# Rows of a weight unit interleaved in HBM across the DMA engines

## What was changed

The host writes the 128 rows of each unit in another order: row 8e + j of a unit, of which j runs over the eight rows of a group and e over the sixteen groups, lies at place 16j + e. The transfer's source is then read through a pattern of three dimensions (e, j, the row), so that each row arrives in the same partition as before. The destination, the bytes and the order of the units are as they were. The kr unit, the activations and the expert tables keep their layout.

```diff
+ENGINES = 16
...
+        def rows_of(t):
+            return t[:]
+
+        def in_stream(n):
+            return a["stream"][n].rearrange("j e c -> e j c")
...
-            sp.dma_start(ring[0][:], a["stream"][0]).then_inc(s_land[0], 16)
+            sp.dma_start(rows_of(ring[0]), in_stream(0)).then_inc(s_land[0], 16)
...
-                    sp.dma_start(unit_slot(u)[:], a["stream"][n]).then_inc(s_land[HOME[u]], 16)
+                    sp.dma_start(rows_of(unit_slot(u)), in_stream(n)).then_inc(s_land[HOME[u]], 16)
...
-            units.append(stages[stage][b * per + p])
+            units.append(stages[stage][b * per + p].reshape(ENGINES, P // ENGINES, SW).transpose(1, 0, 2))
```

## The program it belongs to

```python
h = layer_norm(x, ln_in_g, ln_in_b)
# hybrid_mixer
z = h @ w_in
attn = chunk_causal_attention(q, k, v).reshape(Bsz, S, N_HEADS * V_HEAD)
y = jax.nn.gelu(s5_ssm(u_ssm, lam_re, lam_im, log_dt, b_re, b_im, c_re, c_im, d_skip))
ssm = y * jax.nn.sigmoid(y @ w_glu)
merged = jax.nn.sigmoid(g_attn) * (attn @ w_proj_attn) + jax.nn.sigmoid(g_ssm) * (ssm @ w_proj_ssm)
y = merged @ w_out
h = layer_norm(ALPHA * h + y, ln_mix_g, ln_mix_b)
# peer_ffn: 8 heads, 16 experts for each head and token
q = (h @ w_pq).reshape(Bsz, S, PEER_HEADS, 2, PEER_KEY_HALF)
u = u_tab[et]
act = jax.nn.gelu(jnp.einsum('td,tkd->tk', xt, u))
y = jnp.einsum('tk,tkd->td', gt * act, v_tab[et])
h = layer_norm(ALPHA * h + y, ln_ffn_g, ln_ffn_b)
```

## Where the time went without the edit

| of the kernel before | value |
|---|---|
| median of three timed runs | 612.93 us |
| the profiled execution's own time | 611.94 us |
| span of the profiled core, the slowest (core 4) | 610.1 us |
| spans of all cores | 605.9 to 610.1 us |
| PE busy, share of the span | 387.4 us, 63% |
| DVE busy | 217.8 us, 36% |
| POOL busy | 205.5 us, 34% |
| ACT busy | 80.2 us, 13% |
| DMA moved | 200.72 MB, mean 329 GB/s |

### One profiled run, no edit

One profiled execution on the slowest core, in us unless ns is written; L12 is line 12 of the kernel. 1 busy time (PEld: TensorE's weight loads), 2 busy tenths in 40 slices (PEclk: granted clock), 3 DMA queues, 4 the chain that ended last, 5 costly groups with the idle time before them and its releaser, 6 DMA issues.

```text
span 610.1 us, 5643 instructions; the slowest of 8 cores (605.9 to 610.1 us)
## 1 busy us (share of the span) xinstructions
PE 387.4 (63%) x2152; PEld 150.6 (25%) x2152; DVE 217.8 (36%) x560; ACT 80.2 (13%) x152; POOL 205.5 (34%) x247
## 2 busy tenths in 40 slices
PE   0899689989899879786666558643106205303663
PEld 0543234346544335362110013222000000000000
DVE  6931000039795010100000022776997370173002
ACT  3601213000311343210010012101000000000000
POOL 2399898600055200000000000313536583485310
PEclk9999889999799979797965657765555655655556
DMA  8999999999999999999999999999999999999992
GB/s 253 327 345 342 341 327 335 341 338 344 338 337 316 346 341 347 344 334 330 341 338 347 345 326 335 334 343 338 343 332 340 336 338 342 344 327 341 342 322 80
DMA packets 28172, 200.72 MB, mean 329 GB/s; under 512 B 3401, under 2 KB 3529, under 8 KB 3826
## 3 DMA queue, kind: packets, MB, share of 16 engines
q1 hardware_dynamic: 18432, 131.89, 64.1%
q0 software_dynamic: 9216, 67.11, 32.3%
q10 hardware_dynamic: 498, 1.37, 0.7%
HBM read 200.10 MB, written 0.26 MB: 328 GB/s over the span
## 4 chain that ended last, share of the span: by engine, by line
PE 36%; DMA 29%; POOL 11%; DVE 10%; issue 10%; ACT 4%; DVEq 0%; POOLq 0%; ACTq 0%
DMA ring<-in_stream 11%; DMA extra<-in_stream 10%; PE bank L1161 9%; PE bank L1149 9%; POOL ring L699 7%; PE bank L1171 5%; DVE junk L1075 4%; POOL extra L699 4%; DMA extra<-in_experts_v,idx 3%; DMA ring<-in_experts_v,idx 2%; PE bank L1336 2%; PE bank L1251 2%; PE bank L1143 1%; PE bank L1320 1%; DMA prm<-in_ssm_prm 1%
## 5 line engine op out<-in xcount | busy, mean ns | idle before, releaser
L699 POOL DMA_INDIRECT extra<-in_experts_u,idx x18 | 30.0, 1669 | 201.3 <-DVEq L1064 177.0
L1422 PE MATMUL bank<-ring,wd 128*32 128x512 f32 x160 | 35.2, 971 | 50.8 <-DMA ring<-in_experts_v,idx 50.8
L1149 PE MATMUL bank<-ring,hT 128*32 128x512 f32 x376 | 56.0, 692 | 14.3 <-DMA ring<-in_stream 13.7
L1422 PE MATMUL bank<-extra,wd 128*32 128x512 f32 x96 | 23.2, 1060 | 64.1 <-DMA extra<-in_experts_v,idx 64.1
L1161 PE MATMUL bank<-ring,hT 128*128 128x512 f32 x128 | 58.3, 610 | 2.3 <-DMA ring<-in_stream 2.3
L1075 DVE SCALAR_TENSOR_TENSOR junk<-ring,h_rep 128x2048 f32<-128x2048 f32 x14 | 32.1, 2292 | 40.4 <-DMA ring<-in_experts_u,idx 39.4
L699 POOL DMA_INDIRECT ring<-in_experts_v,idx x20 | 36.1, 1807 | 25.4 <-issue 23.5
L1075 DVE SCALAR_TENSOR_TENSOR junk<-extra,h_rep 128x2048 f32<-128x2048 f32 x18 | 41.3, 2294 | 9.2 <-DMA extra<-in_experts_u,idx 8.5
L820 DVE TENSOR_TENSOR ssm_m<-bank,bb_rows 128x512 f32<-128x512 f32 x16 | 10.3, 684 | 67.3 <-PE bank L1251 67.2
L1161 PEld LDWEIGHTS bank<-ring,hT 128*128 128x128 f32 x128 | 24.3, 194 | 34.3 <-issue 33.1
L699 POOL DMA_INDIRECT ring<-in_experts_u,idx x14 | 15.1, 1082 | 30.5 <-issue 25.7
(11 more groups left out here) (311 smaller groups left out, 629.9 us busy)
## 6 DMA issues: line engine op xcount, KB each, us to landing
ring<-in_stream SPq DMA_DIRECT2D x93, 1024.0 KB, 23.2
extra<-in_stream SPq DMA_DIRECT2D x29, 1024.0 KB, 30.8
x<-in_x SPq DMA_DIRECT2D x2, 1024.0 KB, 8.0
bc_in<-in_ssm_bc SPq DMA_DIRECT2D x1, 1024.0 KB, 15.2
keysT<-in_keysT ACTq DMA_DIRECT2D x1, 1024.0 KB, 11.0
ring<-in_kr SPq DMA_DIRECT2D x1, 512.0 KB, 21.3
ring<-in_experts_v,idx POOLq DMA_INDIRECT x20, 15.1
extra<-in_experts_u,idx POOLq DMA_INDIRECT x18, 15.0
```

Of the source, the lines that this page charges most:

```text
L699: pool.indirect_dma_start(out=slot(g)[:], out_offset=None, in_=a["experts_" + w], in_offset=at_).then_inc(s_gath[g % SLOTS], 16)
L1149: last = pe.matmul(o, source[stage](k), w[:, 512 * j:512 * (j + 1)], start=p == 0, stop=p == parts - 1)
L1422: last = pe.matmul(acc[0][TO * c:TO * (c + 1), :], wd[b % 2][:, i, :], slot(g)[:, 512 * c:512 * (c + 1)], start=False, stop=n == PAIRS * P ...
```

## Expected

The prediction took DMA transfers to bound the kernel almost to its end. Removed 0, added 0 and moved 0 gave 612.5 us as the likeliest time, with a range of 604 to 618.

## On the chip

Run time went up by 24.3%.

The changed kernel took 765.54 us in the median of six runs (757.07 to 772.3) against 612.97 us for the kernel before (six runs, 611.63 to 613.95). The ratio is 1.243, with a 95% interval of 1.239 to 1.247; it leaves out the runs in which one die lagged behind the other, so it isn't quite the ratio of the two medians. The profiled execution took 759.3 us, and its slowest core (core 3) had a span of 757.5 us. The cores lie far apart now, from 672.4 to 757.5 us.

What follows compares the result with a forecast made beforehand.

Steps and rivals of the forecast that it cites:

- Transfers bound the kernel: Almost to the kernel's end, DMA share 1.00 up to about 411 us; a changed unit rate would come through nearly in full.
- the stretch of the units: Where the change acts: last unit issued at 380 us, landing up to some 31 us, so up to about 411 us.
- The change adds no byte, no packet and no wait: In the unit transfers, the prediction said no byte, packet or wait is removed: removed 0, added 0.
- a longer issue is hidden: At the unit transfers' issue, 328 ns in the median; even doubled, hidden behind about 3 us per unit on the wire.
- Only the place of the reads in HBM moves: In the unit transfers, sixteen reads in flight would lie 8 KB apart in place of 64 KB; moved 0 us.
- 64 KB between reads in flight: The distance in HBM that the prediction took for the sixteen unit reads in flight before the change.
- Scattered gathers go at the rate of the units: Gathers at 341 GB/s against units at 337 GB/s, so the rate was taken to hang little on distance in HBM.
- The strongest way to be slower: Sixteen neighbouring unit reads crowd the memory, 330 GB/s, adding 9 us, end 622 us; chance 0.23 for slower by over 0.2%.
- the slowest window that the prediction lists: The slow window of unit transfers, 333 GB/s, in a spread of 333 to 348 while all engines are busy.

## Looking back

### Why the prediction was wrong

**Transfers bound the kernel, and a change of their rate comes through nearly in full: right.** The last weight unit was issued 146.8 us later than before, and the span grew by 147.4 us. This bears out the slower side alone. In the kernel before, the chain of work that ended last was 36% matmuls and 29% transfers, so it isn't shown that faster units would have come through as well. (The prediction let the stretch of the units end at 411 us, from a landing time of at most 31 us; the longest in the kernel before is 37.6 us. Nothing hangs on it.)

**The change adds no byte, no packet and no wait, and a longer issue is hidden: right.** Queue q1 moved 18,432 packets and 131.89 MB in both kernels. The median issue rose from 328 to 537 ns; a kernel with another three-dimensional source had a median issue of 2,130 ns and took 622.7 us.

**Only the place of the reads in HBM moves: wrong, and this is the step that failed.** The prediction looked at the source alone. It took for granted that each DMA engine went on writing the partitions that it had written before, since the destination was unchanged in the code. The main cause of the 24% lies on the write side: with the new pattern of the source the sixteen engines came to hold each other up on the way into the SBUF (the on-chip memory whose 128 partitions take a unit's rows), because at any time they write into too few different parts of it. An 8 KB packet took 571 ns in the median in place of 309 ns, and the units went at about 235 GB/s in place of about 338. Three runs point to it. With the source's pattern of 16 groups of eight rows alone, and the rows beside each other as before, the kernel took 772.35 us (ratio 1.262, interval 1.256 to 1.269). With the old layout and the plain source, but each unit loaded as partitions 0 to 63 and then 64 to 127, it took 785.9 us, with a packet's median of 578 ns. And with two small loads put ahead of the changed kernel's stream, meant to set some engines four rows behind their partners, it took 704.66 us, and six of the eight cores ran at 321 to 337 GB/s between 80 and 120 us in place of 229 to 235. The first shows that the pattern is at fault and the interleaved rows aren't, the second that the same packet times come with a choice of partitions alone, and the third that the loss depends on how the engines stand in time.

What in the pattern does it is the number of groups that the outer dimension counts: 32 groups of four rows took 619.2 us beside 621.5 us for the kernel before, and 128 rows in two halves each took 622.7 us. How rows are dealt to engines isn't in the trace, so the rest is inferred. The Trainium skill, "DMA: Bandwidth & Descriptors", section "The descriptor swizzle", says that in a transfer of 128 partitions engine 0 writes partitions 0 to 3 and 32 to 35, engine 1 writes 4 to 7 and 36 to 39, and so on, each engine at one port of its own. By the Trainium skill, "SBUF — State Buffer", section "Door 1: The DMA port swizzle", partitions that differ by 32 share one of 16 ports, and 0 to 63 reach only eight of them. If an engine is given eight partitions in a row, engines k and k+4 of each half meet at one port. The run with the halves, the gain from four rows out of step, and the good rate with groups of four rows all agree with that; no run shows a single engine's partitions. The limit of 27.2 GB/s for a port, from the same section of the Trainium skill, would give eight ports 218 GB/s, as an estimate. The trace has 8,192 B in 309 ns, which is 26.5 GB/s for one engine, and 225 to 235 GB/s for sixteen while their packets are long. That is a few per cent above the estimate, so if pairs are the cause, they don't meet for the whole of every packet. The prediction's 64 KB between reads in flight likewise took an engine's rows to be eight in a row before the change; with groups of four the reads would lie 32 KB apart, and no run shows which.

**Scattered gathers go at the rate of the units, so the rate hangs little on the place: right as far as it went.** Plain reads with a pitch of 2 KB between rows took 627.5 us (one execution, beside a median of 610.4 us), with a packet's median of 309 ns as before. That is a loss of 17 us, 2.8%, so the place isn't quite without effect. The comparison was sound, but the gathers write in a way that the change left alone (their 8 KB packets took 309 ns in the median before and after), so it couldn't warn of the side that moved.

**The strongest way to be slower, sixteen neighbours that crowd the memory, 622 us: wrong in kind and in size.** The pattern was slow without neighbouring reads, and near reads without the pattern cost about a tenth of it (17 us against 162 us beside the same runs of before). The price was taken from the slowest window that the prediction lists, 333 GB/s, and a little below it, 330; a mechanism that had never acted in that kernel couldn't be seen in its spread.

**What stays open.** The interleaved layout was not run with a pattern that keeps the good rate, so whether it is worth something by itself isn't known. Nor was a unit loaded in two transfers that each spread over all of the SBUF's ports; that would part the choice of partitions from the doubled count of transfers. And no trace names the engine of a packet, so the pairs stay an inference.

### What to carry to other kernels

A transfer has two sides, and the shape of one side's access pattern can change the rate of the other, though neither bytes nor packets change; here the likeliest way is that it changes how rows are dealt to the DMA engines. When a source is reshaped, compare the time of single packets before and after: in these runs a median near twice the old one with no tail (309 to 571 ns) came with the write side, while reads that lay close left the median at 309 ns and lengthened the tail a little (the 99th percentile went from 980 to 1,049 ns). Loads of 64 neighbouring partitions at a time belong to the same trap: here they cost 26%, with layout, source and bytes as before and twice as many transfers.

### What the runs showed of the hardware

Long packets are a state that engines fall into and get out of. Core 1 of the changed kernel left it between 250 and 300 us and went from 232 to 339 GB/s and more with the same transfers, while cores 0 and 3 stayed at 236 to 246 GB/s from 300 to 500 us; this fits the cores of one execution lying 85 us apart. Core 1 didn't get back to the packets of the kernel before: from 300 to 440 us its 8 KB packets took 373 to 379 ns in the median, not 309.

A core can go well beyond the 338 GB/s of the kernel before when another is slow. The window in which core 1 of the changed kernel had gone over to gathers, then the same window of core 0, then two windows of core 0 near its end, and last one of core 2:

```profile
500.00:550.00 50.00, 17.01 (x76) 2.68 (x76) 46.48 (x74) 2.01 (x5) 31.25 (x20) 0.57 1.01 410
...
500.00:550.00 50.00, 29.18 (x137) 11.42 (x136) 19.08 (x94) 5.49 (x14) 6.80 (x7) 0.53 1.02 250
...
650.00:700.00 50.00, 21.07 (x88) 2.27 (x88) 19.58 (x20) 1.68 (x3) 28.92 (x20) 0.50 1.01 401
...
690.00:720.00 30.00, 18.75 (x88) 2.18 (x88) 3.50 (x6) 1.49 (x2) 13.92 (x13) 0.63 1.01 421
...
650.00:700.00 50.00, 15.87 (x68) 1.84 (x72) 18.99 (x18) 1.49 (x2) 28.29 (x16) 0.50 0.99 340
```

Core 0 ran at 250 GB/s while core 1 had 410. It reached 401 and then 421 GB/s itself once core 1 had ended, at 672 us, while cores 2 and 3, both still at work, stayed at 340 and 339 GB/s. Cores 0 and 1 sum to 660 GB/s between 500 and 550 us, against some 676 GB/s (twice 338) before. That agrees with two cores sharing one memory, as the Trainium skill, "HBM Reference", section "Specifications (TRN2)", has it. So the 338 GB/s of the kernel before looks like a limit of the shared memory, and the 235 GB/s after like one of the core's own: between 80 and 120 us cores 0 and 1 sum to 467 GB/s, far below 676.

With the longer waits for weights went a lower clock: the mean granted clock of TensorE on the slowest core was 0.664 after against 0.752 before, and its busy time rose from 387.4 to 445.8 us. Little of this is in the kernel's time, as PE's share of the chain that ended last fell from 36% to 12%.
